# A transformer layer on 8 cores: u's projection in quarters in the opening, attention beside q and g, mixing over positions beside later groups

## The chip, the cores and the metric

The kernel runs on the 8 cores of one Trainium2 chip as one program with eight sets of inputs. Each core computes 1024 of the 8192 tokens (2 samples of 4096) from start to end, with a halo of 128 tokens on either side for keys and values; no core talks to another. The time is the device time in microseconds of the slowest core.

## The reference, cut to what matters

```python
mod = silu(c) @ w_ada + b_ada             # 6 chunks of 2048: shift, scale, gate, for mixer and MLP
h   = x * (1 + scale_mix) + shift_mix
q, k, v, u, g = split(h @ w_in)           # 1024, 256, 256, 1024, 1024 columns
q, k = axial_rope(q), axial_rope(k)
attn = softmax over [keys within 128 positions, 256 context keys, one sink logit]   # 8 heads, 2 kv heads
gm   = gelu(u) * (w_s @ layer_norm(gelu(g)) + b_s)    # w_s: 128x128 over positions, one per group of 128 features
h1   = layer_norm(ALPHA * x + gate_mix * (concat(attn, gm) @ w_out))
y    = layer_norm(ALPHA * h1 + gate_mlp * (relu(modulate(h1) @ w_ff1) ** 2 @ w_ff2))
```

Context keys and values come from `modulate(ctx) @ w_in[:, k and v columns]`, with the constant conditioning.

## The kernel before

All weights lie in HBM as fp32 chunks of 128 partitions x 8192 (a contraction of 2048 by 512 output columns) and are cast to bf16 by the load: 4 MB read, 2 MB written. There are 24 chunks of `w_ada`, 7 of `w_in` (0 and 1: q; 2: k and v; 3 and 4: u; 5 and 6: g), 4 of `w_out`, 16 each of `w_ff1` and `w_ff2`. They go through four slots, `regW0` to `regW3`. The list `WQ` (L245) fixes the order of the loads and the slot of each; POOL's queue issues them in that order and waits before each one until its slot's last content is used up (`used_up`, L260). Small tables and x in token order come over SP's queue. Every engine runs a hand-written list of instructions with semaphores between them; a wait blocks all that stands behind it on its engine. An "ada" is the product of the conditioning vector with one chunk of `w_ada` (64 or 16 small matmuls); chunks 8 to 11 and 20 to 23 are the two gates, which need one more matmul (`gate_row`).

**Opening** (L423 for the loads, L499 for TensorE). In four quarters q of the contraction: load four tiles of x transposed (`XTR`), ada 4+q (scale) and ada q (shift); ScalarE and VectorE make four tiles of h (`HT`); then four of the 16 contraction steps of k/v follow for ten token tiles. Six tiles stay in PSUM banks through all quarters; the other four share one bank and are summed in SBUF (`KVS`) by ScalarE and VectorE. TensorE fills one wait with matmuls without use (`warm`). Then come rope of k, the 256 context tokens (16 tiles in fp32, `CT` to `HCT`, ten by ScalarE and six by VectorE), their keys and values, and the first q group.

**Attention in steps.** 32 pairs (two heads, one token tile each) go through a pipeline that is spread over the projection groups. `step(k)` (L623) on TensorE is: half of a group (8 matmuls), flip of the output of pair k-3, flip of the first p tile of pair k-1, scores of pair k, the other half of the group, p times v of pair k-2, flip of the second p tile of pair k-1. VectorE takes the maxima over 640 columns, ScalarE the exps. The two score tiles of a pair lie in four PSUM banks (`PSD`), p flips in one bank (4), q flips and outputs in another (5), the projection groups in banks 6 and 7. The steps lie beside 15 groups of q, 16 of u and the first 4 of g. Beside q, ScalarE copies the p tiles (L916); beside u and g, VectorE does (L1222).

**u, g and mixing.** In u's 16 groups the weights are stationary and the result is transposed; VectorE copies each (L1298), ScalarE does gelu in pairs, and the result waits in `CAT`. The 16 groups of g (two per token tile) give gelu on ScalarE, statistics on VectorE, a `Sqrt` on ScalarE and a reciprocal on VectorE, then the normalised tile (`z`, GZ). The position mixing of tile t (8 matmuls, two halves, L714) comes two tiles later, and VectorE's `mix_take` (L1316) multiplies it into `CAT`.

**Out and after.** 32 groups `out(n, t)` (n: column chunk, t: token tile), on VectorE three instructions each (`out_take`, L1356: times gate, plus ALPHA times x, statistics), then h is normalised, transposed (`z_flip`, L797) and scaled (`h2_copy`), and the MLP follows in four passes. z flips of the first four tiles come after out(3, 6). The order of banks from out(0, 7) on is a ring of eight (`GROUPS`).

## Time and profile before

| | |
|---|---|
| median of the 3 runs shown | 1623.45 us |
| lowest and highest | 1498.44 and 1674.21 us |
| profiled execution, its time | 1494.44 us |
| its span, slowest core (core 4) | 1492.6 us (cores: 1480.4 to 1492.6) |
| TensorE busy | 1357.9 us, 91% |
| VectorE, ScalarE busy | 648.0 and 337.9 us |
| read from HBM | 311.26 MB |

Engines: PE is TensorE's matmuls, PEld its weight loads, DVE VectorE, ACT ScalarE, POOL GpSimd, SP SyncE. A row of a timeline gives start and length in us, the instruction's line (often a helper's: L456 is the matmul of all projections, L462 a transpose by TensorE, L872 any activation, L1086 any tensor-tensor operation), output<-input by SBUF region or PSUM tile, shapes, count, and in brackets the idle time of the engine before it with what ended it. The length of a matmul row holds the drain of its last one. The stages in which rows are told: opening to 192.1 us, q to 288.5, u to 383.6, g to 453.1, out to 576.7, then the MLP.

### The profile page before, as it was taken

The numbers are of one execution on the slowest core, as the hardware profiler recorded it, in microseconds if no ns is written. First come the engines' busy times: TensorE is split into PE (matmuls) and PEld (weight loads), VectorE is DVE, ScalarE is ACT, GpSimd is POOL, SyncE is SP. The second block draws the span as 40 slices with busy tenths as digits, with TensorE's granted clock in tenths as the row PEclk, the third lists the DMA queues.
The fourth block names the chain that finished last, engine by engine and source line by source line (L and its number), as shares of the span: only waits on it lengthen the run. The fifth ranks groups of instructions, "written<-read, shape, count | busy, mean of one in ns | idle before, by whom it ended". The sixth has DMA issues, their size and how long they took to land.

```text
span 1492.6 us, 21504 instructions; the slowest of 8 cores (1480.4 to 1492.6 us)
## 1 busy us (share of the span) xinstructions
PE 1357.9 (91%) x8102; PEld 655.4 (44%) x8102; DVE 648.0 (43%) x1155; ACT 337.9 (23%) x587; POOL 54.9 (4%) x101
## 2 busy tenths in 40 slices
PE   0345789999999999999999999999999999999996
PEld 0122355665544445444444444444444444444442
DVE  0011466777676665832333222343212343112677
ACT  0100256656562017311000111000111000111332
POOL 2012000000000000000000000000000000000000
PEclk9966899999999999999999999999999999999998
DMA  9999998677769993599324325335234234249222
GB/s 182 203 202 202 211 175 142 120 130 121 190 115 215 220 177 67 93 164 172 79 57 99 71 57 106 64 63 107 57 69 101 57 78 92 57 85 166 89 85 85
DMA packets 23044, 180.02 MB, mean 121 GB/s; under 512 B 3168, under 2 KB 7520, under 8 KB 12448
## 3 DMA queue, kind: packets, MB, share of 16 engines
q0 software_dynamic: 15824, 155.42, 55.3%
q1 hardware_dynamic: 7120, 23.23, 4.6%
q8 instruction: 67, 1.10, 0.3%
q14 instruction: 33, 0.27, 0.1%
HBM read 311.26 MB, written 8.39 MB: 214 GB/s over the span
## 4 chain that ended last, share of the span: by engine, by line
PE 84%; DMA 9%; DVE 2%; issue 2%; ACT 1%; another core or an unknown queue 1%; POOL 0%; DVEq 0%; ACTq 0%; POOLq 0%
PE ps L456 40%; PE psd L456 38%; DMA regW<-w_in 3%; DMA regW<-w_ada 3%; DMA regW<-w_ff 2%; PE ps L462 2%; PE ps L619 1%; PE ps L469 1%; DVE regC L1086 1%; PE psd L598 1%; PE ps L481 0%; ACT regD L872 0%; DVE regD L1086 0%; PE ps L491 0%
## 5 line engine op out<-in xcount | busy, mean ns | idle before, releaser
L456 PE MATMUL ps<-regC,regW 128*128 128x512 bf16 (+1 forms) x1104 | 244.4, 379 | 1.8 <-DVE regC L1091 1.8
L456 PE MATMUL psd<-regC,regW 128*128 128x512 bf16 x1040 | 230.0, 379 | 2.1 <-DMA regW<-w_ff 1.6
L456 PEld LDWEIGHTS ps<-regC,regW 128*128 128x128 bf16 x1104 | 109.0, 99 | 131.4 <-issue 4.5
L456 PEld LDWEIGHTS psd<-regC,regW 128*128 128x128 bf16 x1040 | 101.3, 98 | 125.8 <-issue 4.4
L872 ACT ACTIVATE regD<-psd 128x512 f32<-128x512 f32 x65 | 38.8, 597 | 508.8 <-PE psd L456 508.8
L456 PE MATMUL psd<-regW,regB 128*128 128x512 bf16 x512 | 122.3, 382 | 3.1 <-DMA regW<-w_ff 3.1
L1086 DVE TENSOR_TENSOR regW<-regD 128x512 bf16<-128x512 f32 x64 | 44.3, 692 | 179.7 <-ACT regD L872 179.7
L456 PE MATMUL psd<-regW 128*128 128x512 bf16 x512 | 121.3, 380 | 0.0
L1086 DVE TENSOR_TENSOR regD<-ps,regD 128x512 f32<-128x512 f32 x82 | 56.5, 690 | 136.8 <-PE ps L456 134.8
L872 ACT ACTIVATE regD<-ps 128x512 f32<-128x512 f32 (+1 forms) x95 | 59.8, 629 | 210.5 <-PE ps L456 198.6
L456 PE MATMUL ps<-regW,regB 128*128 128x512 bf16 x448 | 105.8, 379 | 0.0
L456 PE MATMUL ps<-regW 128*128 128x512 bf16 x448 | 105.8, 379 | 0.0
L456 PE MATMUL ps<-regW,regA 128*128 128x512 bf16 x400 | 97.7, 388 | 8.7 <-DVE regD L1086 6.1
L1086 DVE TENSOR_TENSOR regD<-psd,regD 128x512 f32<-128x512 f32 x66 | 45.6, 691 | 117.5 <-PE psd L456 117.4
L456 PE MATMUL psd<-regW,regA 128*128 128x512 bf16 x272 | 71.8, 427 | 23.7 <-DMA regW<-w_in 14.8
L1086 DVE TENSOR_TENSOR regB<-regD 128x512 bf16<-128x512 f32 x48 | 33.2, 692 | 132.2 <-ACT regD L872 132.2
L456 PEld LDWEIGHTS psd<-regW,regB 128*128 128x128 bf16 x512 | 50.2, 98 | 64.5 <-issue 4.9
L456 PEld LDWEIGHTS psd<-regW 128*128 128x128 bf16 x512 | 50.2, 98 | 61.0 <-issue 1.1
L469 PE MATMUL ps<-regW,regC 128*32 128x128 bf16 x512 | 15.1, 303 | 65.0 <-DMA regW<-w_ada 64.1
L1086 DVE TENSOR_TENSOR regA<-regA,regD 128x512 f32<-128x512 f32 x96 | 66.5, 692 | 10.3 <-DVE regD L1086 0.5
L456 PE MATMUL psd<-regW,regC 128*128 128x512 bf16 (+1 forms) x320 | 68.8, 374 | 1.9 <-DVE regC L1086 1.9
L456 PEld LDWEIGHTS ps<-regW 128*128 128x128 bf16 x448 | 43.9, 98 | 52.8
(144 smaller groups left out, 1373.8 us busy)
## 6 DMA issues: line engine op xcount, KB each, us to landing
regW<-w_ff POOLq DMA_DIRECT2D x31, 2048.0 KB, 13.5
regW<-w_ada POOLq DMA_DIRECT2D x23, 2048.0 KB, 24.4
regW<-w_in POOLq DMA_DIRECT2D x7, 2048.0 KB, 18.0
regA<-x_tm SPq DMA_DIRECT2D x8, 1024.0 KB, 24.6
regW<-w_out POOLq DMA_DIRECT2D x4, 2048.0 KB, 19.5
regC<-xT POOLq DMA_DIRECT2D x12, 640.0 KB, 37.3
y<-regA SPq DMA_DIRECT2D x7, 1024.0 KB, 3.9
regB<-xT POOLq DMA_DIRECT2D x4, 640.0 KB, 43.6
```

What stands on the lines that cost most here:

```text
L456: ins = te.matmul(out, lhsT=lhs, rhs=rhs, start=(first and i == 0), stop=(last and i == len(pairs) - 1))
L462: ins = te.transpose(out, src, IDB)
L469: ins = te.matmul(pb[32 * g:32 * g + 32, 0:128].rearrange("p (b j) -> p b j", b=4), lhsT=lhs[:, k, :], rhs=w.rearrange("p (b g j) -> p b g ...
L598: te.matmul(PSD[a][:, 0:384], lhsT=qa, rhs=KT[:, hk, t * 128:(t + 3) * 128], start=True, stop=False)
L619: ins = te.matmul(PSB[5][:, a * 128:(a + 1) * 128], lhsT=PT[(2 * i + a) % 3][:, j * 128:(j + 1) * 128], rhs=vv, start=(j == 0), stop=(j == 4))
L872: return s.activation(out=out, in_=src, func=func, **kw)
L1086: return v.tensor_tensor(out=out, in0=a, in1=b, op=op)
```

## The change

- **Opening.** The loads of each quarter now are ada 4+q, ada q, four xT tiles, a quarter of w_in chunk 2, and a quarter of chunks 3 and 4 each (`UP`, two small buffers, each freed by the parts of the quarter before). After k/v of four token tiles in banks 0 to 3, TensorE makes 22 "parts" a quarter: six k/v tiles and all 16 groups of u, four matmuls each, through banks 4 to 6. VectorE adds each part to fp32 sums in SBUF (in the first quarter ScalarE copies the even ones). u's gelu moves here; `warm` is gone. All context tiles come in one load, after that, and ScalarE does all 16.
- **Attention** lies beside q (15 groups), g (16) and the first four out groups. The score tiles share three banks (one spans banks 0 and 1, one 1 and 2), the scores of a pair wait for both exps of the pair before, and g's groups turn through banks 3, 6 and 7. Beside g, ScalarE copies the second p tile of a pair, after the exps of the next pair; VectorE copies the first.
- **g.** Gelus of two groups together in every second step; 1/sqrt as Ln and Exp on ScalarE, without VectorE's reciprocal. Mixing of tiles 0 to 3 in halves at the start of g steps 5, 7, ... 17 and 18, of tiles 4 to 7 after the first eight groups of the rest of out. VectorE takes a half between its p copy and the maxima of that step.
- **Out.** out(0, 0..3) with attention, then (1, 0..3), (0, 4), (1, 4), (0, 5), ... Adas 10 and 11 with their gate rows, and 17, move into out; 18 and 19 move to after out(3, 4) and (3, 7). z flips come after all out groups. x tiles 0 to 4 are asked for after g, 5 to 7 later; LN1G and LN1B after ada 19. The order of the MLP is the same.

```diff
-        WQ = [("ada", 4, 0), ("ada", 0, 1), ("win", 2, 2), ("ada", 5, 3), ("ada", 1, 0), ("ada", 6, 1), ("ada", 2, 3),
-              ("ada", 7, 0), ("ada", 3, 1), ("win", 0, 3), ("ada", 12, 0), ("win", 1, 1), ("ada", 13, 2), ("ada", 14, 0),
-              ("win", 3, 3), ("ada", 15, 2), ("ada", 16, 0), ("win", 4, 1), ("ada", 8, 2), ("ada", 9, 0), ("win", 5, 3),
-              ("win", 6, 2), ("ada", 10, 0), ("ada", 11, 1), ("ada", 17, 0), ("wout", 0, 1), ("wout", 1, 0), ("ada", 18, 2),
-              ("wout", 2, 1), ("ada", 19, 2), ("wout", 3, 0), ("ff1", 0, 2), ("ff1", 1, 1), ("ada", 20, 0), ("ada", 21, 0),
+        WQ = [("ada", 4, 0), ("ada", 0, 1), ("ada", 5, 0), ("ada", 1, 1), ("ada", 6, 0), ("ada", 2, 1), ("ada", 7, 0), ("ada", 3, 1),
+              ("win", 2, 2), ("raw", 0, 3), ("ctx", 0, 0), ("win", 0, 1), ("ada", 12, 0), ("win", 1, 2), ("ada", 13, 3), ("ada", 14, 0),
+              ("win", 5, 1), ("win", 6, 3), ("ada", 15, 0), ("ada", 8, 2), ("ada", 9, 0), ("ada", 16, 2), ("wout", 0, 0), ("wout", 1, 2),
+              ("ada", 10, 3), ("wout", 2, 1), ("ada", 11, 3), ("ada", 17, 3), ("wout", 3, 0), ("ada", 18, 3), ("ada", 19, 3),
+              ("ff1", 0, 2), ("ff1", 1, 1), ("ada", 20, 0), ("ada", 21, 0), ("ff1", 2, 2), ("ada", 22, 0), ("ff1", 3, 1), ("ada", 23, 0)]
...
+        OUT_ADA = {(0, 6): ("ada", 10), (1, 7): ("gate", 10), (2, 1): ("ada", 11), (2, 3): ("gate", 11), (2, 5): ("ada", 17),
+                   (3, 4): ("ada", 18), (3, 7): ("ada", 19)}
+        SC = [PSS[:, 0:640], PSS[:, 896:1536]]
+        MIX_AT = {5: (0, 0), 7: (0, 1), 9: (1, 0), 11: (1, 1), 13: (2, 0), 15: (2, 1), 17: (3, 0), 18: (3, 1)}
+        OUTS = [(1, 0), (1, 1), (1, 2), (1, 3), (0, 4), (1, 4), (0, 5), (1, 5), (0, 6), (1, 6), (0, 7), (1, 7)]
+        OUTS += [(n, t) for n in (2, 3) for t in range(NT)]
+        OUT_MIX = {nt: (4 + i // 2, i % 2) for i, nt in enumerate(OUTS[:8])}
...
             for q in range(4):
+                load_w("ada", 4 + q)
+                load_w("ada", q)
                 for k in range(4 * q, 4 * q + 4):
                     load_xT(k)
+                load_rows(2, q, wt("win", 2)[:, 4 * q:4 * q + 4, :], d_kv[q].up(0))
...
+                for i in range(2):
+                    if q > 0:
+                        e.wait_ge(*t_part.at(q - 1, 13 + 8 * i))
+                    load_rows(3 + i, q, UP[i], d_up[i].up(q))
...
+                for n in range(NPART):
+                    if n >= 3:
+                        te.wait_ge(*part_taken(q, n - 3))
...
+                    mm(part_bank(q, n), pairs).then_inc(*t_part.up(q, n))
...
+            for gi in range(10):
+                u_gelu(gi)
...
+            for k in range(16):
+                act(HCT[k], CT[:, k, :], AF.Identity, bias=MODCOL[0][:, k, 1:2], scale=MODCOL[1][:, k, 1:2]).then_inc(*s_hct.up(k))
+            for gi in range(10, 16):
+                u_gelu(gi)
...
                 te.wait_ge(*s_qt.at(hk, t))
                 te.wait_ge(*s_kt.at(min(t + 2, NH - 1)))
+                if i > 0:
+                    te.wait_ge(*s_exp.at(2 * i - 1))
                 for a in range(2):
                     h = 4 * hk + 2 * p + a
-                    if i > 0:
-                        te.wait_ge(*s_exp.at(2 * (i - 1) + a))
...
+            for gi in range(18):
+                k = g_step(gi)
+                if gi < 2:
+                    q_copy(1, NT - 2 + gi)
+                if gi % 2 and gi >= 3:
+                    g_rstd((gi - 3) // 2)
+                if k < NP:
+                    exps(k)
+                p_copy(2 * (k - 1) + 1)
+                if gi % 2:
+                    if gi < 16:
+                        g_gelu(gi - 1)
+                        g_gelu(gi)
+                    if gi >= 3:
+                        z((gi - 3) // 2)
...
+            for gi in range(20):
+                k = g_step(gi)
+                idle = MG[(gi + 1) % 3]
+                step_copies(k, True)
+                if gi in BB_AT:
+                    bb_take(BB_AT[gi], idle)
+                elif gi in MIX_AT:
+                    if gi == 5:
+                        v.wait_ge(*v_bb.at(7))
+                    mix_take(*MIX_AT[gi], MIX_BANK[MIX_AT[gi]])
+                step_head(k)
...
+                if gi % 2 and 3 <= gi < 18:
+                    g_bias((gi - 3) // 2)
+                step_tail(k)
+                if gi % 2 == 0 and 2 <= gi < 18:
+                    g_stats(gi // 2 - 1)
+                if gi >= 18:
+                    out_take(0, gi - 18)
...
+            for t in range(2, 4):
                 out_take(0, t)
+            for n, t in OUTS:
+                if n == 3:
+                    break
+                out_take(n, t)
+                out_extra(n, t)
+                if (n, t) in OUT_MIX:
+                    mix_take(*OUT_MIX[n, t], PSB[BANK[("mix",) + OUT_MIX[n, t]]])
```

## Rows read from the trace of the kernel before

**Rows 1.** Stages: length; busy us (count) of PE, PEld, DVE, ACT, POOL; PEclk; DMA; GB/s
```profile
0.00:192.10 192.10, 88.89 (x802) 43.53 (x803) 34.67 (x79) 24.22 (x35) 25.76 (x47) 0.80 0.99 199
192.10:288.50 96.40, 89.57 (x934) 55.69 (x935) 65.59 (x139) 59.30 (x135) 2.23 (x5) 1.00 0.80 144
288.50:383.60 95.10, 94.81 (x944) 58.73 (x942) 71.61 (x175) 55.58 (x105) 3.14 (x7) 1.00 0.75 134
383.60:453.10 69.50, 67.88 (x478) 33.90 (x475) 47.04 (x135) 43.13 (x56) 2.03 (x4) 1.00 0.70 149
453.10:576.70 123.60, 119.20 (x721) 56.60 (x722) 84.22 (x168) 20.53 (x26) 3.17 (x7) 0.99 0.87 179
576.70:1492.60 915.90, 897.52 (x4232) 406.92 (x4232) 344.86 (x462) 135.09 (x235) 18.60 (x34) 0.99 0.44 90
```

**Rows 2.** Timeline of TensorE, opening: start us, us, instruction, [idle before it, releaser]
```profile
28.33 1.90 PE L469 MATMUL ps<-regW,regC 128*32 128x128 bf16 x64 [28.33 <-DMA regW<-w_ada]
...
40.63 1.90 PE L469 MATMUL ps<-regW,regC 128*32 128x128 bf16 x64 [10.40 <-DMA regW<-w_ada]
...
73.83 1.90 PE L469 MATMUL ps<-regW,regC 128*32 128x128 bf16 x64 [5.21 <-DMA regW<-w_ada]
...
180.43 6.40 PE L456 MATMUL psd<-regW,regA 128*128 128x512 bf16 x16 [3.31 <-DMA regW<-w_in]
```

**Rows 3.** Timeline of TensorE, start of the out stage
```profile
456.14 8.55 PE L456 MATMUL psd<-regW,regC 128*128 128x512 bf16 x32 [1.91 <-DVE regC L1086]
...
464.97 7.07 PE L456 MATMUL psd<-regW,regC 128*128 128x512 bf16 x32
```

**Rows 4.** Timeline of VectorE, end of the opening
```profile
165.78 1.28 DVE L1086 TENSOR_TENSOR regD<-ps,regD 128x512 f32<-128x512 f32 x2
...
170.44 0.75 DVE L1086 TENSOR_TENSOR regC<-psd,regA 128x256 f32<-128x256 f32 x2
...
171.96 0.75 DVE L1086 TENSOR_TENSOR regC<-ps,regA 128x256 f32<-128x256 f32 x2
```

**Rows 5.** Timeline of ScalarE, end of the opening
```profile
158.08 4.04 ACT L872 ACTIVATE regC<-regD 128x256 bf16<-128x256 f32 x8 [0.58 <-DMA regD<-ctxT]
```

**Rows 6.** Timeline of all engines, two attention steps of u's stage
```profile
307.83 0.79 ACT L872 ACTIVATE regD<-psd,regD 128x640 bf16<-128x640 f32 x1
...
308.97 0.44 PE L462 MATMUL ps<-regD 128*128 128x128 bf16 x5 [0.20 <-ACT regD L872]
...
309.58 0.49 DVE L1225 COPY regD<-ps 128x640 bf16<-128x640 bf16 x1 [0.42 <-PE ps L462]
...
309.99 1.54 DVE L1232 TENSOR_REDUCE regD<-psd 128x1 f32<-128x640 f32 x2
...
312.00 0.79 ACT L872 ACTIVATE regD<-psd,regD 128x640 bf16<-128x640 f32 x1 [2.42 <-DVE regD L1094]
...
313.68 1.28 ACT L872 ACT_TABLE_LOAD   x1
...
314.97 1.15 ACT L872 ACTIVATE regC<-regA 128x512 bf16<-128x512 f32 x2
```

**Rows 7.** Groups by line and shape, 192 to 577 us: count, busy us, mean ns, idle before
```profile
L872 ACT ACTIVATE regD<-ps 128x640 bf16<-128x640 bf16 x28 | 19.8, 706 | 11.9 <-PE ps L462 11.9
...
L872 ACT ACTIVATE regB<-regB,regD 128x1024 bf16<-128x1024 f32 x8 | 9.9, 1240 | 5.8 <-DVE regD L1094 5.8
```

**Rows 8.** Timeline of VectorE, mixing halves at the start of the out stage
```profile
465.43 1.11 DVE L1094 SCALAR_TENSOR_TENSOR regB<-ps,regD 128x128 f32<-128x128 f32 x4
...
467.43 1.12 DVE L1094 SCALAR_TENSOR_TENSOR regB<-ps,regD 128x128 f32<-128x128 f32 x4
```

**Rows 9.** Timeline of VectorE, out groups that waited for x
```profile
473.99 0.69 DVE L1094 SCALAR_TENSOR_TENSOR regA<-regA,regB 128x512 f32<-128x512 f32 x1 [1.78 <-DMA regA<-x_tm]
...
482.07 0.69 DVE L1094 SCALAR_TENSOR_TENSOR regA<-regA,regB 128x512 f32<-128x512 f32 x1 [6.00 <-DMA regA<-x_tm]
```

**Rows 10.** The page, part 6: DMA issues, size each, median us to landing
```profile
regW<-w_ff POOLq DMA_DIRECT2D x31, 2048.0 KB, 13.5
```

779 lines of the change are left out of this document (331 added, 448 removed).

## The prediction

> **What bounds the kernel now.** I read the table of stages first [rows 1]. In the opening (0 to 192.1 us) the DMA share is 0.99 and TensorE is busy 88.9 us at a mean clock of 0.80: loads set the pace. In the four middle stages (q 96.4, u 95.1, g 69.5, out 123.6 us) TensorE is busy 93 to 99.7%. From the first FF1 group on 915.9 us follow that the change doesn't touch; I keep them. So the idea can pay in one place: u's 256 matmuls move to where TensorE waits for loads. What matters is what the opening, the shared attention steps and the out stage pay for it. For those I read the timelines of the engines stage by stage, below.
>
> **Prices in the opening.** Two weight chunks that follow each other on the queue are used 12.3 us apart (28.33, 40.63); in the 33.2 us to 73.83 two more chunks and four xT tiles land, so a tile is (33.2 - 24.6)/4 = 2.15 us [rows 2]. Sixteen matmuls of 512 columns take 3.46 us at the full clock (32 in 7.07 with the last one's drain) [rows 3], and 6.4 us when TensorE has just waited [rows 2].
>
> **The opening.** Before, w_in chunk 0, the last load it needs, is used at 180.43 [rows 2], and the first attention step starts 11.7 us later, at the stage's end. The change puts two chunks (u's columns, in quarters) ahead of chunk 0: 2 x 12.3 = 24.6 us, so it lands at about 205. On POOL's queue each u piece waits for the u parts of the quarter before, and ada(4+q) stands behind it. A quarter of loads is about 43 us (2.75 chunks and four tiles), a quarter's parts on TensorE 22 x 0.87 = 19 us: these issues still run ahead of the transfers, no cost.
> In the last quarter the vector work decides. kv starts near 173 and costs 6.4 us, then 22 parts come at 0.87 us (four matmuls). VectorE adds a part in 0.64 us and takes a k/v tile in 1.52 us (170.44 to 171.96) [rows 4]. From the eighth part (about 187) it has 14 parts and 7 tiles: 14 x 0.64 + 7 x 1.52 = 19.6 us, done at 207. ScalarE now does all 16 ctx tiles at 0.505 us [rows 5], 8.1 us, and only after u_gelu(9), which waits for part 15 (199): done at 208. Then, estimates from [rows 2, 3, 4]: ctx keys 6.1 us (as many columns as 16 full matmuls, after a wait), ctx values 3.6, q(0,0) 3.5, its rope 2.1, flips and copies between them 3.5: first step at about 226.8, +34.7 us. If the vector work hid behind the loads, +25 would be left; with the low clock through to q(0,0), +42.
>
> **q steps.** The same instructions; the scores now wait for both exps of the step before, but VectorE and ScalarE are ahead there (TensorE busy 93%): 0. If not, 0.4 us in 15 steps, 6 us. **u's stage** is gone: -95.1 us.
>
> **g with attention.** This is the step that costs. TensorE alone needs about 5.5 us a step (u's 95.1 us over 16, less 6 us for the adas and gate rows in it). I follow the loop from exp to exp in [rows 6]. A pair of exps blocks ScalarE for 1.68 us (312.00 to 313.68); the flip of p starts 0.35 us after its exp (307.83 + 0.79, 308.97); VectorE's copy of it 0.61 us later (309.58), and the maxima, 1.54 us, 0.41 us after that. Two things change. The odd p tile is now copied by ScalarE *after* the step's exps, 0.70 us [rows 7], and the next even flip waits for that copy, since both use one bank; the scores stand behind the flip on TensorE. And on odd g steps VectorE takes a mixing half between its p copy and the maxima: 2.0 us from one half to the next (465.43, 467.43), 1.85 net [rows 8].
> Odd step: exps 1.68, small exp 0.2, copy 0.7, flip 0.3, to VectorE and its copy 1.1, mixing 1.85, maxima and minimum 1.85, back to ScalarE 0.2: 7.9 us. Even step, bound on ScalarE itself: exps 1.68, copy 0.65, a table load 1.28, two gelus 1.15 [rows 6], z 1.24 [rows 7], a table load 1.28: 7.3 us. The new Ln and Exp with their loads, about 3 us, fall into the odd step's wait for VectorE, with some 1.8 us to spare: 0; without that cover 3 us in 8 steps. g steps 0 to 4 have no mixing: 6 to 7.5 each. Sum to the end of g's last matmul: 115.5 us against 69.5: +46.0. Bounds: 99 (16 x 5.5 and 11 us of bias rows, mixing, adas and gates on TensorE) and 130.
> What a table switch costs has a rule against it. In the row the gelu starts 0.01 us after a load of 1.28 us, and the load starts as the exps end [rows 6]. The Trainium skill (ScalarE: Activation LUTs, What ACT_TABLE_LOAD costs) states some 2.66 us for every switch, a drain included; by that the 16 loads of the even steps would add 22 us, an estimate from that page. The trace of before doesn't agree, so I go by the row.
>
> **Out.** From g's last matmul to the first FF1, 123.6 us before. After it come now: four out groups (13.8 us) with the rest of attention, 22.8 us; 28 groups x 3.46 = 96.8; eight mixing halves 1.8; five adas and two gate rows 6.8: 128.2. Waits on top:
> - x. It is asked for right after g, as before. Before, VectorE met tile 0 20.9 us after g's end (473.99) and tile 1 29.0 us after it (482.07) [rows 9], and nobody cared. Now out_take(0,0) stands ahead of mix_take(4,0) and (4,1), and out(0,4) needs both. An out group is 2.25 us on VectorE (three instructions of 0.69 with waits), a half 1.95 [rows 8, 9]. After x(1) it has three takes, then two pairs: (4,1) is ready 43 us after g, TensorE at 37.5. With the next pairs (4.2 us on VectorE against 3.7) 8.2 us. Lower bound 0, if x comes sooner; upper 15.
> - Loads by POOL's order. w_out 3 stands behind ada 17, whose slot is free only after ada 11 at out(2,1); with 13.5 us from issue to landing [rows 10] and 12.3 for the second it is 3.5 us late. ada 19 is issued after ada 18 at out(3,4) and used three groups (10.4 us) later: 3.8 us late. ff1 0 stands behind ada 19: 26 us after out(3,4), 11.5 us after TensorE is done with ada 19; LN1G and LN1B, 1 MB each, are asked for just then, +3 of at most 7. A2 and B2, z flips and h2 copies (about 10 us) lie in this wait; if it went, they would be the wait.
> - After a wait the clock is low for a moment: 32 matmuls took 8.55 instead of 7.07 us after 1.91 us idle [rows 3]. Four such waits, partly inside the others: 2 us.
> Sum 128.2 + 8.2 + 3.5 + 3.8 + 14.5 + 2 = 160.2, less about 1 us of overlap: 159. +35.4 us.
>
> **Sum.** 34.7 - 95.1 + 46.0 + 35.4 = +21.0 us, which I round to +20. The profiled execution took 1494.4 us (span 1492.6): 1514 us. The median shown is 1623.45, 129 us above that; the fastest run shown, 1498.44, is the one like it. My number is against 1494.4.
>
> **Rivals.**
> - *TensorE stays the limit in g.* For it: it was in u's stage (94.8 of 95.1 us busy [rows 1]). Against: the order on ScalarE. g is then 99 us, the opening, with less vector work on the path, +28, out +30: 1494 + 28 - 95 + 30 + 30 = 1487. Faster by over 2% needs out's waits halved as well: 1464 or so.
> - *The clock falls in g*, the one that ends clearly slower. TensorE was busy 46% of the opening at a clock of 0.80, 93% of the q stage at 1.00 [rows 1]. In g it has 5.7 us of work in my 7.5, 76%, with a gap in each step. At a clock of 0.75 that work is 7.6 us, and its part of the loop grows: 1.5 to 2 us a step, +28 us: 1542. It decides once the gap in a step passes some 2 us, after which the clock was low at 456.14 [rows 3].
> - *A table switch costs as much again as its load*: two in each even step, 16 x 1.28 = 20 us: 1534. Against it the two entries in [rows 6]. It is what the Trainium skill's page above amounts to.
> - *Loads come in time*: the 22 us of w_out 3, ada 19 and ff1 0 go, h2's 10 us stay: 1502.
> - *The change doesn't do what it says*, u's parts not fitting beside the loads. VectorE adds 22 parts, 14 us, in a quarter of 43 us: they fit; I give it nothing.
>
> **Chances.** My forecast (1495 to 1530), a loop-bound g with late loads: 0.50. TensorE-bound g: 0.15. Clock falls: 0.15. Loads in time: 0.12. Table switch: 0.03. Both savings at once, below 1464.5: 0.05. About 2% is what a measurement of this kernel can tell from no change: below 1464.5 faster, above 1524.3 slower. Slower gets the clock, the switch and a quarter of the forecast: 0.30; faster 0.05; the rest 0.65. Range for 8 in 10: 1478 to 1543, from a TensorE-bound g with some waits gone to the falling clock.
>
> **What would show it.** In the profile after: the first attention step at 220 to 234; ScalarE's ctx tiles ending after 205; g steps of 7 to 8 us, the even flip of p waiting for ScalarE, three or four table loads in two steps; TensorE waiting for VectorE at out(0,4), for w_out before out(3,0), for w_ada after out(3,7), for w_ff before FF1; 916 us from there on. A g step near 5.7 us, or FF1 before 575 us, would make the prediction wrong; so would a granted clock under 0.95 between 227 and 440.

## The result and the profile after

The changed kernel takes 1545.21 us (median of four runs, 1543.9 the fastest). Against the kernel before, the ratio of its times is **1.031, 95% interval 1.029 to 1.033**: slower by 3.1%, some 46 us. I had forecast 1514 us, with 1543 as the upper end of the range, and "within 2%" as the likeliest verdict. The profiled execution spans 1543.4 us on its slowest core, 7, against 1492.6 before. (Some executions of every kernel here run with one die at a lower clock and take up to 1735 us; the ratios leave them out, the medians do not, above all the first one of 1623.45 us and adas_in_g's 1503.7 below.)

The stages, by the same table as [rows 1]: length, busy time (instructions) of TensorE, its weight loads, VectorE, ScalarE and GpSimd, then the granted clock, the DMA engines' share and GB/s.

```profile
0.00:228.60 228.60, 127.56 (x1026) 63.27 (x1027) 76.61 (x138) 41.33 (x65) 29.03 (x52) 0.86 0.98 189
228.60:328.80 100.20, 91.56 (x937) 55.79 (x936) 65.60 (x139) 59.42 (x133) 2.37 (x5) 0.99 0.75 130
328.80:449.80 121.00, 104.14 (x956) 61.70 (x954) 79.13 (x213) 72.79 (x140) 2.38 (x5) 0.94 0.51 88
449.80:628.30 178.50, 137.24 (x928) 67.08 (x925) 105.28 (x231) 32.40 (x44) 5.29 (x10) 0.90 0.73 147
628.30:1543.40 915.10, 898.80 (x4232) 407.33 (x4232) 342.39 (x453) 131.48 (x232) 18.08 (x33) 0.99 0.47 95
```

Row by row: the opening, the q steps, g with attention, the out stage, and the rest. Against [rows 1] the opening has grown by 36.5 us, q by 3.8, u's 95.1 us are gone, g has grown by 51.5 and out by 54.9; the rest is 0.8 shorter. Together +50.8 us. Two columns matter most: the clock, 0.94 in g and 0.90 in out where it was 1.00 and 0.99, and the DMA share, 0.51 in g and 0.73 in out.

TensorE's timeline at the opening's end (start, length, instruction, and the wait before it with its releaser):

```profile
212.14 0.37 PE L501 MATMUL ps<-regD 128*128 128x128 bf16 x2 [5.53 <-ACT regA L846]
212.37 6.32 PE L495 MATMUL pss<-regC,regW 128*128 128x256 bf16 x32
...
228.60 3.31 PE L495 MATMUL ps<-regW,regA 128*128 128x512 bf16 x8
```

TensorE is through with u's parts at 206.5, then waits 5.53 us for ScalarE, takes the context keys at the lower clock (6.32 us) and starts the first attention step at 228.60. ScalarE shows why it was late: it stood 16.7 us until the first sum of u was there, and takes the context tiles behind ten gelus.

```profile
189.16 1.28 ACT L846 ACT_TABLE_LOAD   x1 [16.69 <-DVE regB L1068]
...
201.73 7.96 ACT L846 ACTIVATE regC<-regW,regD 128x256 bf16<-128x256 f32 x16
```

In g, ScalarE's pairs of exps (start of the first one of even, odd and next even step), with what precedes them, and TensorE at the odd steps between:

```profile
370.66 0.79 ACT L846 ACTIVATE regD<-pss,regD 128x640 bf16<-128x640 f32 x1 [4.64 <-DVE regD L1076]
...
379.74 0.79 ACT L846 ACTIVATE regD<-pss,regD 128x640 bf16<-128x640 f32 x1
...
396.39 0.79 ACT L846 ACTIVATE regD<-pss,regD 128x640 bf16<-128x640 f32 x1
...
403.76 0.79 ACT L846 ACTIVATE regD<-pss,regD 128x640 bf16<-128x640 f32 x1 [4.64 <-DVE regD L1076]
...
410.00 1.28 ACT L846 ACT_TABLE_LOAD   x1 [0.47 <-DVE regD L1076]
411.30 0.79 ACT L846 ACTIVATE regD<-pss,regD 128x640 bf16<-128x640 f32 x1
```

```profile
368.18 1.90 PE L520 MATMUL pss<-regW,regD 128*32 128x512 bf16 x16 [1.13 <-DVE regA L1076]
370.01 2.60 PE L495 MATMUL ps<-regW,regA 128*128 128x512 bf16 x8
...
401.27 1.05 PE L520 MATMUL ps<-regW,regD 128*32 128x512 bf16 x16 [1.13 <-DVE regA L1076]
402.25 1.90 PE L495 MATMUL pss<-regW,regA 128*128 128x512 bf16 x8
```

From the odd exps to the even ones it is 9.08 us in the first pair of steps (370.66 to 379.74) and 7.54 in the other (403.76 to 411.30); from even to odd always 7.37. Before both, TensorE waited 1.13 us at the ada for VectorE's mixing products. After the first wait the ada took 1.90 us and eight matmuls 2.60, after the other 1.05 and 1.90: a lower granted clock, 1.55 us. Four of the six adas and gate rows in g show it on this core.

The out stage, the waits of TensorE, then those of VectorE for x; the second of these is behind TensorE's first two, the third behind its third (the gate row):

```profile
491.51 0.58 PE L698 MATMUL pss<-regD,regA 128*128 128x128 bf16 x4 [4.54 <-DVE regB L1068]
...
502.61 6.25 PE L495 MATMUL ps<-regW,regC 128*128 128x512 bf16 x16 [10.52 <-DVE regC L1068]
...
553.18 1.10 PE L530 MATMUL pss<-regD 128*128 128x512 f32 x2 [2.38 <-DVE regD L1106]
...
574.22 6.29 PE L495 MATMUL ps<-regW,regC 128*128 128x512 bf16 x16 [4.97 <-DMA regW<-w_out]
...
613.32 1.90 PE L508 MATMUL pss<-regW,regD 128*32 128x128 bf16 x64 [7.52 <-DMA regW<-w_ada]
...
628.27 6.57 PE L495 MATMUL pss<-regC,regW 128*128 128x512 bf16 x16 [8.41 <-DMA regW<-w_ff]
```

```profile
474.02 0.69 DVE L1076 SCALAR_TENSOR_TENSOR regA<-regA,regB 128x512 f32<-128x512 f32 x1 [1.55 <-DMA regA<-x_tm]
...
489.17 0.69 DVE L1076 SCALAR_TENSOR_TENSOR regA<-regA,regB 128x512 f32<-128x512 f32 x1 [13.07 <-DMA regA<-x_tm]
...
543.33 0.69 DVE L1076 SCALAR_TENSOR_TENSOR regA<-regA,regB 128x512 f32<-128x512 f32 x1 [10.60 <-DMA regA<-x_tm]
```

Every place that I had named is there. x tile 1 comes 24 us after g's end, but tile 2 only 39 us after it: VectorE stands 13.07 us, and the mixing of tiles 4 and 5 and out(0,4) stand behind it. Groups behind a long wait take 6.25 to 6.57 us and not 3.6. What POOL asked for at the start of the out stage, in the kernel before and in the changed one:

```profile
453.62 0.53 POOL L412 DMA_DIRECT2D regW<-w_ada  x1 [6.92 <-PE psd L456]
```

```profile
450.29 0.53 POOL L448 DMA_DIRECT2D regW<-w_ada  x1 [14.96 <-PE pss L495]
450.81 0.54 POOL L448 DMA_DIRECT2D regW<-w_out  x1
```

Before, the next chunk followed 33 us later (486.39); now a second one follows at once. By the trace's landings, tile 2 was there 31.5 us after g's end before, and 39.3 us after it now.

### The profile page after: what moved, and what is told of

It is laid out like the page before. It is cut to its first block, busy times and chain, and to the rows that moved or that the text cites. A ratio compares the mean times of both kernels' runs of the same rounds, so it can differ in the third digit from the quotient of the medians.

```text
span 1543.4 us, 21594 instructions; the slowest of 8 cores (1531.0 to 1543.4 us)
## 1 busy us (share of the span) xinstructions
PE 1359.3 (88%) x8070; PEld 655.2 (42%) x8070; DVE 669.0 (43%) x1172; ACT 337.4 (22%) x612; POOL 57.2 (4%) x104
## 4 chain that ended last, share of the span: by engine, by line
PE 70%; DMA 19%; DVE 4%; issue 3%; ACT 2%; POOL 0%; SPq 0%; DVEq 0%; ACTq 0%; POOLq 0%
PE ps L495 34%; PE pss L495 31%; DMA regW<-w_ada 5%; DMA regW<-w_ff 4%; DMA regW<-w_in 3%; DMA regA<-x_tm 3%; DMA regD<-gln_bT 2%; DMA regW<-w_out 2%; ACT regD L846 2%; PE ps L501 2%; DVE regD L1199 1%; DVE regC L1068 1%; DVE regA L1076 1%; PE ps L508 1%; PE ps L634 1%
## 5 line engine op out<-in xcount | busy, mean ns | idle before, releaser
L495 PE MATMUL pss<-regC,regW 128*128 128x512 bf16 (+1 forms) x1072 | 240.3, 383 | 10.2 <-DMA regW<-w_ff 10.2
L495 PE MATMUL ps<-regC,regW 128*128 128x512 bf16 x1072 | 238.2, 379 | 0.0
L495 PEld LDWEIGHTS pss<-regC,regW 128*128 128x128 bf16 x1072 | 106.4, 100 | 138.1 <-issue 17.1
L495 PE MATMUL pss<-regW 128*128 128x512 bf16 x512 | 120.9, 379 | 0.0
L495 PE MATMUL pss<-regW,regB 128*128 128x512 bf16 x512 | 120.9, 379 | 0.0
L1068 DVE TENSOR_TENSOR regD<-pss,regD 128x512 f32<-128x512 f32 x67 | 46.2, 690 | 105.6 <-PE pss L495 105.6
L495 PE MATMUL ps<-regW,regC 128*128 128x512 bf16 x272 | 66.6, 402 | 15.5 <-DVE regC L1068 10.5
L495 PEld LDWEIGHTS pss<-regW,regB 128*128 128x128 bf16 x512 | 50.2, 98 | 60.4
L495 PEld LDWEIGHTS pss<-regW 128*128 128x128 bf16 x512 | 50.1, 98 | 60.4
L495 PEld LDWEIGHTS ps<-regW,regA 128*128 128x128 bf16 x512 | 49.2, 100 | 56.0 <-issue 9.7
## 6 DMA issues: line engine op xcount, KB each, us to landing
regW<-w_ff POOLq DMA_DIRECT2D x31, 2048.0 KB, 13.1
```

The source lines that it names most:

```text
L495: ins = te.matmul(out, lhsT=lhs, rhs=rhs, start=(first and i == 0), stop=(last and i == len(pairs) - 1))
L1068: return v.tensor_tensor(out=out, in0=a, in1=b, op=op)
```

## Experiments

A stage is read on one core whose clock is not held down (below): from the first step's q flip to the last q rope (q), to the first out group (g), to FF1 (out). The changed kernel's core 7 has 228.2 us for the first step, then 100.3, 121.9 and 177.9. The letter is the chip; runs of one letter can be laid beside one another. Each row is one core of one profile, unless it gives a range. Within one profile the out stage differs by 4 to 16 us among cores that are not held down (changed kernel 168.4 to 179.3, load_order 174.0 to 179.6, x_first 153.9 to 161.5, early_loads 159.6 to 164.0), so a few us between two rows of that column say nothing.

| run | chip | median us | ratio to before (95%) | first step | q | g | out |
|---|---|---|---|---|---|---|---|
| x_first | A | 1534.1 | 1.0286 (1.0263 to 1.0309) | 222 | 99 to 101 | 119 to 122 | 154 to 162 |
| load_order | A | 1547.4 | 1.0376 (1.0321 to 1.0432) | 222.1 | 100.6 | 121.9 | 179.6 |
| ada_even | A | 1546.4 | 1.0370 (1.0328 to 1.0413) | 221.7 | 100.2 | 116.5 | 170 to 186 |
| ctx_first | A | 1534.4 | 1.0288 (1.0265 to 1.0310) | 216.5 | 99.7 | 121.6 | 177.0 |
| changed_again | B | 1544.1 | 1.0312 (1.0291 to 1.0334) | 225.9 | 100.5 | 121.7 | 179.0 |
| mix_late | B | 1537.7 | 1.0270 (1.0250 to 1.0290) | 226.7 | 99.5 | 110.6 | 181.5 |
| p_on_vector | B | 1531.9 | 1.0232 (1.0214 to 1.0250) | 227.4 | 99.0 | 107.7 | 182.3 |
| no_gelu_table | B | 1530.2 | 1.0215 (1.0195 to 1.0236) | 225.8 | 99.4 | 106.7 | 179.4 |
| ada_behind | A | 1539.0 | 1.0325 (1.0274 to 1.0377) | 221.6 | 100.5 | 113.8 | 178.2 |
| early_loads | A | 1536.6 | 1.0298 (1.0222 to 1.0374) | 222.0 | 100.5 | 121.7 | 164.0 |
| no_u_loads | A | 1526.5 | 1.0249 (1.0202 to 1.0297) | 211.1 | 100.7 | 121.8 | 177.2 |
| all_parts | A | 1519.7 | 1.0156 (1.0098 to 1.0214) | 215.6 | 100.7 | 106.1 | 159.8 |
| three_adas_unloaded | A | 1517.2 | 1.0156 (1.0136 to 1.0175) | 222.9 | 99.0 | 121.9 | 152.2 |
| adas_in_g | A | 1503.7 | 0.9996 (0.9983 to 1.0009) | 218.6 | 100.3 | 112.6 | 140.8 |
| z_sooner | C | 1484.9 | 0.9953 (0.9937 to 0.9968) | 218.9 | 99.1 | 112.6 | 136.6 |
| z_sooner_p_sooner | C | 1495.0 | 1.0027 (1.0017 to 1.0037) | 218.6 | 99.9 | 122.6 | 136.9 |

**A warning first.** On chip A, many an execution of a changed kernel had a pair of neighbouring cores at a clock of 0.80 through a whole stage. In x_first's profiled execution, the slowest core, 4, is one of them: 1532.0 us at a mean clock of 0.946, where core 7 took 1513.2 at 0.968. Below, the q stage of its core 4 and of its core 7:

```profile
223.00:333.00 110.00, 105.98 (x927) 63.39 (x928) 65.48 (x139) 59.23 (x133) 2.12 (x4) 0.80 0.73 119
```

```profile
223.00:322.00 99.00, 90.29 (x935) 55.50 (x936) 65.58 (x139) 59.39 (x133) 2.35 (x5) 1.00 0.75 132
```

The same instructions take 110 us there and 99 here. Such a pair adds 10 to 20 us to the time of the slowest core. Of the 37 executions of variants on chip A that enter the ratios, 14 had one or more: all three of x_first, three of four of all_parts, two of four of ada_even, ada_behind and early_loads, none of ctx_first, three_adas_unloaded and adas_in_g. None of the kernel before on the same chip had one, none of seven of the changed kernel on others. x_first's 1534 us hides that its other cores were through in 1512 to 1522, while adas_in_g's ratio leaves out two such executions (1514.9 and 1516.0 us). So stages, not times, carry the verdicts here; the ratios of most rows of chip A are pulled up by such pairs.

**changed_again.** The changed kernel once more.

> The changed kernel itself, so that the stages of the runs beside it are read on one chip. Every theory expects what was measured: a ratio to the kernel before of 1.029 to 1.033, g of some 122 us from the last rope of q to the first out group (core 7 of the changed kernel: 328.5 to 450.4), out of 170 to 178 us from there to FF1. A ratio outside 1.02 to 1.04 would say that differences of 10 us between jobs mean nothing.

Ratio 1.0312, g 121.7, out 179.0: from the first step on, the slowest cores' stages on different chips compare to 1 or 2 us.

### The out stage

**x_first.**

```diff
+                if (kind, i) == ("ada", 10):
+                    e.wait_ge(*d_xt[3].at(0))
                 load_w(kind, i)
```

> Of the changed kernel, POOL asks for ada 10 and w_out 2 only once x tile 3 has landed. In the changed kernel's trace VectorE stood 13.07 us at out_take(0,2) for x tile 2 while those two chunks (4 MB, issued 0.7 and 1.2 us after g's end) were on the way, and TensorE then waited 4.5 us at mix(5,1) and 10.5 us at out(0,4), whose 16 matmuls took 6.25 us. Theory (x is late because two weight chunks share the transfers with it): x tile 3 is there by 25 us after g's end, out(0,4) starts 14 us earlier, its group takes 3.5 us, and some 1.5 us of waits at (0,5) and (0,6) come in from VectorE's 4.1 us for an out tile and a mixing half against TensorE's 3.7: -15 us, FF1 15 us earlier. Rival A (VectorE's own work ahead of mixing of tile 4 holds out(0,4)): -2 to -5 us. Rival B (ada 10 and w_out 2 are then late): TensorE waits for w_ada after out(0,6) or for w_out at out(2,0), and the gain is below 5 us.

x tile 3 has landed by 14.7 us after g's end (439.8 on core 7), when POOL goes on; the waits at mix(5,1) and out(0,4) are gone, two of 0.67 us stand where they were forecast. POOL's issue, then TensorE:

```profile
454.46 0.53 POOL L448 DMA_DIRECT2D regW<-w_ada  x1 [28.94 <-DMA regA<-x_tm]
```

```profile
485.50 3.61 PE L497 MATMUL ps<-regW,regC 128*128 128x512 bf16 x16 [0.67 <-DVE regC L1070]
...
579.81 1.90 PE L510 MATMUL pss<-regW,regD 128*32 128x128 bf16 x64 [3.79 <-DMA regW<-w_ada]
...
594.25 6.49 PE L497 MATMUL pss<-regC,regW 128*128 128x512 bf16 x16 [8.21 <-DMA regW<-w_ff]
```

The stage is 154 to 162 us on six cores, against 168 to 179 for the changed kernel: 17 us less by the medians, 24 on core 7, by the theory's mechanism and a little more than its 15. The chunks and tiles show how they meet: in the changed kernel tile 1 and ada 10, asked for 0.1 us apart (450.2 and 450.3), landed together (473.9 and 474.1), and so did tile 2 and w_out 2 (450.7 and 450.8, then 489.1 and 489.3). The Trainium skill (Trainium Kernel Development and Optimization, Key Constraints) says that what SP's and POOL's queues ask for runs on the same 16 DMA engines and interleaves; by that, weight chunks asked for beside x take their share of these engines and delay it. The trace agrees: tile 2 at 39 us with them, tile 3 by 15 without. Rivals A and B fall. The late loads of w_out 3, ada 19 and ff1 0 remain.

**load_order.**

```diff
-  ("ada", 11, 3), ("ada", 17, 3), ("wout", 3, 0), ("ada", 18, 3), ("ada", 19, 3), ("ff1", 0, 2), ("ff1", 1, 1),
+  ("ada", 11, 3), ("wout", 3, 0), ("ada", 17, 3), ("ff1", 0, 2), ("ada", 18, 3), ("ff1", 1, 1), ("ada", 19, 3),
```

> Of the changed kernel, POOL's order alone: w_out 3 ahead of ada 17, ff1 0 ahead of ada 18, ff1 1 ahead of ada 19. In the changed kernel TensorE waits 5.0 us for w_out 3 (and its next group takes 6.3 instead of 3.5 us), 7.5 us for ada 19, and 8.4 us before FF1 for ff1 0, of which VectorE and ScalarE fill 4.3 with h2 tiles. Theory (these three stand behind issues that wait for TensorE): w_out 3's wait and its slow group go (-7.8), ada 19 travels alone and is some 3 us late instead of 7.5 (-4.5), FF1 then follows h2 about 9 us after ada 19 (-4): about -16 us. Rival A (the transfers themselves are too slow, not their place in the queue): w_out 3, ada 19 and ff1 0 are awaited as before, 0 to -4 us. Rival B (only ff1 0 gains, ada 19's chain of vector work sets FF1): -4 us.

Nothing came of it: 179.6 us, rival A. The wait for w_out 3 went, others grew, at the gate row of ada 11 (5.72 us for 2.38) and at ada 19 (11.62 for 7.52):

```profile
552.58 2.04 PE L530 MATMUL pss<-regD 128*128 128x512 f32 x2 [5.72 <-DVE regD L1106]
...
612.87 1.90 PE L508 MATMUL pss<-regW,regD 128*32 128x128 bf16 x64 [11.62 <-DMA regW<-w_ada]
```

**early_loads.** With x_first, and ada 18 and 19 used sooner from other slots:

```diff
+  ("ada", 11, 3), ("wout", 3, 0), ("ada", 18, 2), ("ada", 17, 3), ("ff1", 0, 2), ("ada", 19, 3), ("ff1", 1, 1),
...
+  OUT_ADA = {..., (2, 5): ("ada", 18), (2, 7): ("ada", 17), (3, 4): ("ada", 19)}
```

> The changed kernel with x ahead of ada 10 and w_out 2, as in the run that did this alone (out stage 154 to 161 us instead of 170 to 178), and with the late loads asked for sooner: w_out 3 behind ada 11, ada 18 in the slot of w_out 1 and used after out(2,5), ada 17 after (2,7), ada 19 after (3,4), ff1 0 behind ada 17. Changing POOL's order alone had given nothing: w_out 3's wait went, but ada 19, in a slot that is free only after out(3,4), then took 21 us and was awaited 11.6 us. Theory (what matters is how long before its use the slot of ada 19 comes free, 18 us being too little): no wait for w_out 3, ada 19 or ff1 0 over 1 us, FF1 8 to 10 us after the last out group and not 22; out stage 122 to 132 us behind four groups of attention, say 130 to 140 in all, -30 to -37 us against the changed kernel. Rival A (the transfers are simply at their limit there): a new wait of 5 us or more at ada 17, 18 or ff1 0, and -16 to -22 us. Rival B (vector work on h2 sets FF1): -25 us.

164.0 us, no better than x_first alone: rival A again, with new waits of 7.7 us at the gate row, 3.8 and 4.2 us at ada 17 and 19. Two orders, the same sum. In that half of the stage the DMA engines have no idle time. Below, 20 us from 520 us on (DMA share is the last but one column, 1.03); the next two slices of 20 us have 1.01:

```profile
520.00:540.00 20.00, 11.20 (x55) 4.47 (x54) 11.03 (x17) 0.00 (x0) 0.53 (x1) 0.81 1.03 184
```

**three_adas_unloaded.** x_first, without the loads of ada 17, 18 and 19; their matmuls read what lies in the slot, so its result is wrong.

```diff
+                if kind == "ada" and 17 <= i <= 19:
+                    continue
```

> The changed kernel with x ahead of ada 10 and w_out 2, and the loads of ada 17, 18 and 19 left out: their matmuls, takes and places stay, with what lies in the slot (so that part of the modulation is wrong). In the runs so far the out stage was 154 to 161 us with x first, whatever order the later chunks were asked for in, with the DMA engines' share at 1.0 from 50 us behind g's end on and some 28 MB to bring from g's end to FF1 (x 8, w_out 4, ada 10, LN 2, ff1 4); g's DMA share was 0.51. Theory (the out stage is as long as its transfers: at 170 to 200 MB per ms 6.3 MB take 31 to 37 us, of which TensorE's own 128 us let some 25 to 30 be saved): out stage 128 to 135 us. Rival A (places in the queue and slots, not the volume: only ada 19's wait and what stands behind it go): 145 to 150 us. Rival B (vector work or TensorE's clock sets the stage): above 150.

152.2 us (149.0 to 152.4 over the cores): some 5 to 10 us off x_first and far from the theory's 128 to 135. It lies at the border of rivals A (145 to 150) and B (above 150), so volume alone was not the limit. What is left is B's kind, vector work and the clock behind it:

```profile
527.39 0.69 DVE L1080 SCALAR_TENSOR_TENSOR regA<-regA,regB 128x512 f32<-128x512 f32 x1 [16.51 <-DMA regA<-x_tm]
```

```profile
537.24 2.05 PE L534 MATMUL pss<-regD 128*128 128x512 f32 x2 [7.52 <-DVE regD L1110]
539.08 8.71 PE L499 MATMUL ps<-regW,regC 128*128 128x512 bf16 x32
...
584.48 1.08 PE L512 MATMUL pss<-regW,regD 128*32 128x128 bf16 x64
596.01 5.78 PE L499 MATMUL pss<-regC,regW 128*128 128x512 bf16 x16 [6.77 <-ACT regC L850]
```

VectorE stood 16.5 us for x tile 7, which is asked for only after v_cat(7,1), and the copy for gate row 11 stood behind it: 7.5 us, and 1.6 for the clock. And from the last ada to FF1 10.4 us pass with A2, B2, z flips and h2 tiles: the rival term of my own prediction ("if it went, they would be the wait").

**adas_in_g** follows from both. g has half of its transfer time free, so ada 10 and 11 and their gate rows go there, adas into even steps, gate rows behind the odd groups; with x first, ctx tiles first and p copies on VectorE (below).

```diff
-        G_ADA = {3: 15, 5: 8, 9: 9, 13: 16}
-        G_GATE = {7: 8, 11: 9}
+        G_ADA = {2: 15, 4: 8, 6: 9, 8: 10, 10: 11, 12: 16}
+        G_GATE = {5: 8, 7: 9, 9: 10, 11: 11}
...
+        OUT_ADA = {(0, 5): ("ada", 17), (2, 1): ("ada", 18), (3, 1): ("ada", 19)}
```

> The changed kernel with x ahead of w_out 2, ctx tiles ahead of u's gelus, odd p copies of g on VectorE, and six adas (15, 8, 9, 10, 11, 16) and four gate rows in g, where the DMA share was 0.51, so that 4 MB less are left for the out stage (three adas instead of five). Theory (transfers set the out stage, g's loop has room for two more adas of 1.05 us and two gate rows): opening -5.5 us, g 108 to 112 us, out stage 135 to 145 us: about 1487 to 1495 us, 0.995 to 1.00 of the kernel before. Rival A (volume is not what binds): out stage 154 to 161, 1505 to 1510 us, 1.01. Rival B (slots 0 and 2 in g: an ada every second step is late, waits for w_ada in g or for w_out 0 at its end): g 120 us and over, 1500 or more. A pair of cores whose granted clock stays at 0.81 for a stretch adds some 15 us in any case.

The theory holds in its parts: first step -4.3 us against the run beside it, g 112.6, out 140.8 (136.8 to 141.9 over the cores), executions of 1491.2 to 1492.6 us, ratio 0.9996. This takes back the whole 3.1%. Whether the moved bytes or the moved gate rows, which no longer wait behind x tile 7, did more in the out stage it does not tell.

**z_sooner.** The first z flips and h2 tiles between out(3,6) and out(3,7), as the kernel before had them.

```diff
-        GROUPS += [("ztr", 0, kk) for kk in range(8)]
+            if (n, t) == (3, 6):
+                GROUPS += [("ztr", 0, kk) for kk in range(8)]
```

> adas_in_g again, with the first z flips and h2 tiles between out(3,6) and out(3,7) as in the kernel before, which is possible since ada 19 is used after out(3,1) there. In adas_in_g TensorE waited 7.6 us for ScalarE's h2 tiles ahead of FF1 and the first FF1 group took 5.2 us. Theory (the moved ada 18 and 19 had taken h2's cover away): this wait goes to under 1.5 us and the group takes 3.6, -6 to -8 us: 1484 to 1486 us, 0.995 of the kernel before. Rival A (ff1 0 is not there yet, its load having been hidden behind that wait): a wait for w_ff of 4 us or more, -2 to -3 us. Rival B (the three takes of tiles 4 to 6 and the h2 tiles queue up on VectorE): a wait for VectorE at out(3,7) or FF1, -3 us.

1484.9 us, ratio 0.9953 (0.9937 to 0.9968): **the only version whose interval lies below the kernel before**, by 6 us of 1491. That is half a per cent, well inside the 2% from which I call a change of this kernel faster, so it is no gain to speak of. The theory's wait ahead of FF1 went from 7.59 to 0.51 us; 1.89 us for ScalarE came in ahead of out(3,7). Its stages (core 3), to be laid beside [rows 1]:

```profile
0.00:219.30 219.30, 126.00 (x1026) 62.80 (x1026) 76.67 (x138) 40.93 (x65) 28.80 (x52) 0.87 0.99 194
219.30:318.30 99.00, 90.31 (x935) 55.48 (x936) 65.55 (x139) 59.44 (x133) 2.37 (x5) 1.00 0.77 139
318.30:430.60 112.30, 102.27 (x1003) 61.25 (x1001) 87.72 (x233) 64.11 (x125) 3.44 (x7) 1.00 0.73 133
430.60:567.20 136.60, 127.95 (x880) 63.32 (x877) 100.88 (x221) 26.58 (x38) 3.70 (x7) 0.98 0.89 191
567.20:1482.70 915.50, 897.56 (x4232) 407.10 (x4232) 345.01 (x462) 135.20 (x235) 18.62 (x34) 0.99 0.44 90
```

### The g stage

**ada_behind.** The adas and gate rows move from `mid()`, ahead of the group's second eight matmuls, to `before_pv()`, behind them, in the same step.

> Of the changed kernel, the adas and gate rows of the g stage stay in their odd steps but come behind the second eight matmuls of the group, not ahead of them, so that TensorE has work while VectorE empties the mixing bank. In the changed kernel TensorE waits 1.1 to 1.2 us there; where the granted clock then is low (ada 8 in 1.90 us, eight matmuls in 2.5 to 3.0 us) the even exps follow the odd ones after 9.0 to 9.3 us, in the one such step at the full clock (ada 9 in 1.05 us) after 7.5 us. Theory (the g stage lost its last 8 us to the clock that fell behind these waits, the loop of 7.4 and 7.5 us being what I had predicted): granted clock in g 0.99 to 1.00, pairs of 14.2 to 14.9 us, g 122 to 111 to 113 us, and no more. Rival A (the wait itself is the loss and the clock only colour): 5 waits of 1.1 us, g 116 us. Rival B (the order on TensorE doesn't matter, another wait takes the place of this one, with the clock down as before): g 120 to 122.

The theory, 0.8 us above its range: granted clock 1.00 where it was 0.94 in the same stretch, steps of 7.4 and 7.5 us, g 113.8. Below, the whole g stage of ada_behind, then of the changed kernel's core 7 and core 4:

```profile
322.10:435.90 113.80, 98.83 (x973) 60.33 (x971) 79.63 (x214) 72.60 (x140) 2.77 (x6) 1.00 0.54 93
```

```profile
328.50:450.40 121.90, 105.04 (x973) 62.57 (x970) 80.03 (x214) 73.09 (x140) 2.75 (x6) 0.94 0.51 88
```

```profile
326.20:445.10 118.90, 102.03 (x973) 62.01 (x971) 80.10 (x214) 72.85 (x140) 2.85 (x6) 0.97 0.55 90
```

So the loop was 14.9 us a pair of steps, 1.5 more where the clock fell, and on the slowest core of the changed kernel it fell in four pairs. The same program prices the clock by itself: cores 4 and 5, where it fell twice, are through g in 118.9 and 118.6 us, and in ctx_first, whose g is the same, cores 3 and 7, where it fell once, in 117.2. That is some 1.5 us each time, 6 us for four. The other 2 us that ada_behind takes off are mostly waits: the step with the first ada, at the full clock in both, falls from 8.4 to 7.2 us, as rival A would have it, while the one with ada 9 stays at 7.5.

**ada_even.** `G_ADA = {4: 15, 6: 8, 10: 9, 14: 16}`, `G_GATE = {8: 8, 12: 9}`.

> Of the changed kernel, the adas and gate rows of the g stage move from odd steps (3, 5, 7, 9, 11, 13), where they wait until VectorE has emptied the mixing bank, to the even step behind each. In the changed kernel a pair of g steps takes 16.4 us from exp to exp, and the loop goes: exps of the even step, ScalarE's p copy, flip, VectorE's copy of it and four mixing products, TensorE's ada, 8.3 us of its matmuls up to the even scores, maxima, a table load of 1.28 us. Theory (that the ada waits behind mixing puts VectorE's mixing into TensorE's part of the loop): a pair falls to 14.5 us, TensorE's waits of 1.1 us at the adas and gate rows go, and g gets 10 to 12 us shorter, 121 to 110 us. Rival A (the loop is ScalarE's and VectorE's alone, as I had predicted: odd 7.9, even 7.3 us, adas beside it): 0 to -2 us. Rival B (the even steps, which hold two table loads, two gelus and a z, get longer by the ada, 1.1 us each): +5 us.

g 116.3 to 119.0, not 110. The steps take 7.1 and 7.8 us, 14.9 a pair as in ada_behind: the clock is back but for one to three falls a core (0.96 to 0.99), the loop is no shorter, and one step of 9.4 to 11.0 us waits up to 2.5 us for an ada that is now wanted at another moment. The theory that mixing lay in TensorE's part of the loop falls; what it had seen was the clock. The time did not fall: the out stage was 170 to 186 us, and two of four executions had a pair of slow cores.

**mix_late.** As ada_even, with `step_head(k)` ahead of `mix_take(...)`.

> Of the changed kernel, adas and gate rows in the even g steps, as in the run before that did this alone, and VectorE takes a mixing half (1.85 us) after the score maxima of the step, not ahead of them. Moving the adas alone brought g from 122 to 117 us, not to 110: pairs without an ada took 14.9 to 15.1 us, with even exps 7.1 us ahead of odd ones, which is the chain I had predicted (exps, ScalarE's copy, flip, VectorE's copy, mixing, maxima). Theory (VectorE's mixing ahead of the maxima sets the odd steps): even to odd exps 5.3 to 5.8 us, a pair 13 to 13.5 us, g 105 to 108 us, -14 to -17 us against the changed kernel. Rival A (TensorE's matmuls set a pair: 5.5 us a step with its adas beside): the odd exps come earlier and the even ones do not, 0 to -2 us against the adas alone, g 115 to 117. Rival B (TensorE's next group waits for the mixing bank, now emptied later): a wait of over 1 us ahead of each even group, g 122.

g 110.6. Even to odd exps 5.9 us, as expected (7.4 in the changed kernel, 7.1 in ada_even), but odd to even 7.9: of 1.5 us won in the one, 0.4 are lost in the other. The clock is 1.00. Between the theory (105 to 108) and rival A.

**p_on_vector.**

```diff
                 step_tail(k)
+                if 0 <= k - 1 < NP:
+                    p_copy(2 * (k - 1) + 1)
```

> Of the changed kernel, the odd p tiles of g's steps are copied by VectorE at the end of the step instead of by ScalarE behind the next exps. Theory (the flip of the even p tile waits for that copy, and it is on the loop once in a pair): TensorE's waits of 1.0 to 1.3 us for ScalarE at this flip go, 0.7 us a pair of steps come off, g 4 to 7 us shorter, since the other flip of a pair stands behind 8.3 us of TensorE's own work. Rival A (VectorE is as full as ScalarE: 0.5 us more in each step, and the copy waits for p times v): g 0 to 4 us longer. Rival B (both flips of a pair are on the loop): -11 us.

g 107.7, 14 us less, twice the theory and past rival B, for two reasons: even to odd exps went from 7.4 to 6.3 us (1.1, since ScalarE's wait for the flip goes too, not only its 0.7), and the clock stayed at 1.00, which is worth the 6 us of ada_behind. Odd to even stayed at 7.5. TensorE still waits at the adas as before (1.09 us at ada 9, 390.74); only the wait at the flip is gone.

**no_gelu_table.** `act(GG..., AF.Identity)` in `g_gelu`: g is left without its gelu, so the result is wrong, and all 14 table loads of the stage go.

> Of the changed kernel, the gelu of g is replaced by a plain copy through the same activation instruction (so g is not activated), which needs no other table: the 14 to 16 table loads of the g stage go, and nothing else. Theory (the loop holds the load that brings the exponential back, 1.28 us between maxima and exps, once in a pair; the other lies beside TensorE's 8.3 us): -9 to -10 us, g 122 to 112. Rival A (my prediction: even steps are set by ScalarE itself, both loads on the loop): -18 to -20 us, g 103. Rival B (a switch costs about twice its load): -20 us or more, and ScalarE's entries behind a former load start over 1.28 us earlier, beyond what the load took. Rival C (ScalarE is nowhere on the loop): 0.

g 106.7, 15 us less, between theory and rival A. By steps: the step with the gelus (odd to even exps) goes from 7.5 to 6.3 us, the other stays at 7.4. That is 1.2 us a pair, one load of 1.28 us, seven times; the other 6 or 7 us are the clock again, at 1.00 here. So one of the two loads is on the loop, as the theory has it, and ScalarE's chain is not what sets that step. Rival B falls: no entry starts later than the 1.28 us. In the trace of the changed kernel a load of 1.28 us starts at 410.00 and the exp stands at 411.30; by the Trainium skill (ScalarE: Activation LUTs, What ACT_TABLE_LOAD costs) a switch is 2.66 us with a drain. By that, an estimate from that page, it would have been some 1.4 us more a switch than these rows show; the rows decide.

**z_sooner_p_sooner.** The odd p copy ahead of the divisors and the gate addition on VectorE.

> As the one beside it, and VectorE copies the odd p tile of a g step right behind the score maxima, ahead of the divisors, the gate addition and the scaling of outputs. In adas_in_g TensorE waited 1.45 us in each odd step for this copy (at its next even flip), the steps being 7.4 and 7.5 us. Theory (that copy is on the loop in both steps, 1.0 to 1.5 us of small work ahead of it): steps of 6.3 to 6.8 us from gi 4 to 12, g 112 to 104 us, 1476 to 1479 us, 0.99 of the kernel before. Rival A (VectorE then waits for TensorE's flip in the even step, where it comes last): even steps unchanged, -4 us against the run beside it. Rival B (scaling of outputs comes later and holds the o flips): 0.

A miss in direction: g 122.6 against 112.6, steps of 8.1 and 8.8 us where they were 7.4 and 7.5. The wait of 1.45 us that I had read as one for the p copy is in front of the next group's first eight matmuls, whose bank the gate addition frees (z_sooner):

```profile
375.12 1.89 PE L497 MATMUL ps<-regW,regA 128*128 128x512 bf16 x8 [1.45 <-DVE regD L1077]
```

In this run VectorE, then TensorE:

```profile
370.65 0.49 DVE L1201 COPY regD<-ps 128x640 bf16<-128x640 bf16 x1 [1.63 <-PE ps L503]
```

```profile
372.09 0.38 PE L700 MATMUL ps<-regD,regA 128*128 128x128 bf16 x4 [1.62 <-DVE regD L1115]
...
380.63 1.89 PE L497 MATMUL ps<-regW,regA 128*128 128x512 bf16 x8 [1.84 <-DVE regD L1077]
```

Here VectorE stands 1.63 us at the p copy until TensorE's flip is done, the wait that rival A had named, and what is behind it comes later: the mixing at 372.09 waits 1.62 us for the copy of the ada's result out of its bank, and in the other step the gate addition is late and the wait is 1.84 us. Rival A had its wait right and its price, a smaller gain, wrong. The wait's operation and tile have to be looked up (L1077 is the addition, L1073 in adas_in_g), not only the engine that it is for.

### The opening

**ctx_first.** The 16 `HCT` activations ahead of all `u_gelu`, small copies between them.

> Of the changed kernel, ScalarE takes the 16 ctx tiles (7.96 us) ahead of all gelus of u, which it does behind them, between its small copies. In the changed kernel ScalarE stands idle for 16.7 us up to 189.2, takes ten gelus until 201.6 with gaps of 0.6 to 1.5 us, then ctx tiles until 209.6, and TensorE waits 5.5 us for it before ctx keys (212.37), with the matmuls behind it at the lower clock (6.32 us for 32 of 256 columns). Theory (ctx tiles stand behind gelus that nobody needs there): ctx keys start at about 206.8 when TensorE is through with u's parts, -5.5 us, -7 with the clock. Rival A (ctx comes late: it is asked for behind u's last rows and lands only about 200): ScalarE waits for the DMA and ctx tiles end at 208 to 209, -1 us. Rival B (w_in chunk 0, which lands behind ctx, is the limit for q(0,0)): a wait for w_in ahead of q(0,0) and at most -2 us.

TensorE's wait ahead of the context keys is 1.7 us, not 5.5, and the first step is at 216.5 where the runs beside it have 221.7 to 222.5: -5.5 us, the theory.

**no_u_loads.** `load_rows(3 + i, q, ...)` only for q == 0; the later quarters multiply what lies there, so u is wrong.

> Of the changed kernel, the rows of w_in for u are loaded for the first quarter only; the later quarters multiply what lies there (so u is wrong), with the same matmuls, vector work and waits. Theory (my opening: two chunks more to load, 24.6 us, and about 10 us of vector work behind them): three quarters of the chunks, 18.4 us of transfers, go; the kv group of the last quarter starts 15 to 18 us earlier and the first attention step 14 to 18 us earlier. Rival A (TensorE and VectorE, not loads, set the opening since u was added: 22 parts of a quarter and VectorE's additions): 0 to -5 us. Rival B (every quarter waits for ada's chain, which the loads of adas pace): -18 us at kv but under -10 at the first step, since ctx and w_in chunk 0 are late.

The last quarter's k/v starts at 159.4 where ada_behind has 170.1, the first step is at 211.1 against 221.6: -10.5 us, less than the theory's 14 to 18 and more than rival A's 0 to 5, and 51.5 to 51.7 us from k/v to the first step in both. So the vector work behind the loads costs what it did, and of 18.4 us of transfers 10.5 are on the path; the rest of the quarter is TensorE's and VectorE's (kv there waited 4.03 us for ScalarE's h tile, not for a load).

**all_parts.** x_first, early_loads, ctx_first, ada_even, mix_late and p_on_vector at once.

> The changed kernel with all of it: x ahead of ada 10 and w_out 2, the late loads sooner, ctx tiles ahead of u's gelus, adas and gates of g in even steps, mixing behind the maxima, odd p copies on VectorE. Theory (the waits are separate, each gain is had in full until TensorE sets the g stage at some 6 us a step): opening -5.5, g 122 to 98 to 102 us, out -33 us: -58 us, 1485 us where the changed kernel has 1544, 0.99 of the kernel before. Rival A (what g gains, the loads of w_out, ada and x give back, since they are asked for at g's end): -35 us, 1.01 to 1.02. Rival B (VectorE becomes the bound of g with both p copies and mixing): g 108 us, -48 us.

1503.2 us in the one execution without a slow pair of cores, 1519.7 in the other three. That one is 41 us below the changed kernel's 1544, between rival A (35) and rival B (48). The opening gives what it gave alone; g is 106.1 (pairs of 13.5 us), only 1.6 below p_on_vector alone and not the theory's 98 to 102; the out stage stays at 160, as early_loads had shown.

## Why the prediction was wrong

The sum, term by term, against the profiled execution (predicted, measured, us):

| step | predicted | measured |
|---|---|---|
| opening | +34.7 | +36.5 |
| q steps | 0 | +3.8 |
| u's stage | -95.1 | -95.1 |
| g with attention | +46.0 | +51.5 |
| out stage | +35.4 | +54.9 |
| rest | 0 | -0.8 |
| sum | +21.0 | +50.8 |

**Opening, right in its end and its total.** First step predicted at 226.8, seen at 228.6. ScalarE's context tiles end late (209.6, I had 208), TensorE waits for them. The split was not right: no_u_loads takes 18.4 us of transfers away and gains 10.5, so less of u's loads is on the path than my 24.6 us, and more of the quarters' own work. That the total came out within 2 us is in part luck.

**q, missed by 3.8 us.** "0. If not, 0.4 us in 15 steps, 6 us." The lower bound of 0 was taken; 1.4 us are the first eight matmuls at the lower clock (3.3 us, not 1.9). The rest was not tried.

**g: the size of the loop right, one half of its mechanism and the clock missed.** I had 7.9 and 7.3 us, 15.2 a pair; at the full clock it is 14.9. The half with the mixing is the chain that I had: taking ScalarE's copy or the mixing out of it shortens it by 1.1 and 1.2 us (p_on_vector, and mix_late against ada_even). The other half, 7.3 us "bound on ScalarE itself", is not: the copy's going leaves it at 7.5, both table loads' going takes one of them off, 1.2 us, and ScalarE waits for VectorE's maxima in it (0.47 us at 410.00). Its size was luck. On top come 6 us of clock, my rival with 0.15, whose threshold was wrong: "it decides once the gap in a step passes some 2 us". The gaps in these steps are 1.1 to 1.3 us, two in a step with an ada, and the clock fell. The sign that I had set for it, under 0.95 from 227 to 440, would not have caught it: that stretch has 0.96, g alone 0.94. I had also taken the adas to run beside the loop; they wait for VectorE to empty the mixing bank, which cost some 2 us. Ln and Exp brought no loads (14 loads in 16 steps, all for the gelus and back), at no cost to the sum.

**Out: the failed step.** I had waits of 8.2 (x and VectorE), 3.5 (w_out 3), 3.8 (ada 19) and 14.5 (ff1 0 and LN), and 2 for the clock. Measured: 15.1 at mix(5,1) and out(0,4), 2.4 at the gate row, 5.0, 7.5, 13.1 from ada 19's end to FF1, 2.9 in the attention steps; and the clock, in the groups behind waits, 2.7 + 2.7 + 0.8. The largest error is x, 8.2 us for 15.1 and its slow group: "after x(1) it has three takes" assumed tiles 2 and 3 at hand, as they nearly were in the kernel before (landed 31.5 and 34.4 us after g's end). But there one weight chunk was asked for beside them; here w_out 2 follows ada 10 by half a microsecond, and tile 2 is 8 us later. x_first shows the whole wait, with all that hangs on it, to be worth 17 to 24 us. All the waits that I had named are there, all but the one ahead of FF1 longer, and the gate row's, behind x tile 7, was not named. With three adas more than before in the stage, a chunk asked for alone took 17 to 22 us to land (ada 19: 595.9 to 613.2), the second of two 29 to 31 (w_out 3: 544.9 to 573.9). I had gone by 13.5 and 25.8, from [rows 10], a row of less busy stretches. The same page of the kernel before has a row of the out stage's own loads:

```profile
regW<-w_out POOLq DMA_DIRECT2D x4, 2048.0 KB, 19.5
```

I had also put these waits down to places in POOL's order; two other orders gave nothing. What helped was to ask in another stage.

**Range and chances.** The case that came is my own forecast's mechanism with its unknowns all at the upper end, plus a part of the clock rival. I had added these as alternatives; they go together, since the groups behind most waits run at the lower clock. The 0.30 for slower was too low. The table switch that costs as much again as its load (0.03) did not come; nor did loads in time, nor a TensorE-bound g.

## What to carry to other kernels

When a stage that kept TensorE busy is removed, list what else it carried: here adas, their loads and the time for them. They move to stages that are full, while the stage that the change makes long (g) leaves half of its DMA time unused: POOL stands there until a slot is used up. Price transfers by rows from a stretch as busy as the new one, ask for what is needed next before what is needed later, on whichever queue, and count for each wait of a microsecond on TensorE also the slower matmuls behind it. And removing several waits in one loop is not additive: the first one that goes brings the clock back. Where the same program runs on eight cores, compare them before running anything: here those with fewer falls of the clock gave its price.

## What was not expected of the hardware

- Behind a wait of 1.13 us, with one of 1.27 at the flip before it, the granted clock was lower in four pairs of steps of the slowest core (ada 1.90 us for 1.05), in others not (401.27), and on other cores in two. Taking away about 1 us of gap in any of four ways (ada_behind, p_on_vector, mix_late, no_gelu_table) gave a clock of 1.00 all through g; in p_on_vector and no_gelu_table the wait at the ada was still there. Which of the gaps decides stays open.
- Two neighbouring cores held 0.80 to 0.81 for some 160 us, in one execution and not in the next: from the end of the opening in x_first and ada_even (110 us for a stage of 99), from the out stage on in early_loads and all_parts. It came in most executions of some variants on one chip, in none of the kernel before there, and once on chip C (z_sooner_p_sooner, 1519 us). It begins some 8 us behind a wait of TensorE (core 4 of x_first: 5.54 us until 207.2, then 0.81 from 215; core 0 of early_loads: 3.95 until 556.4, from 565; core 0 of all_parts: 4.49 until 512.5, from 520), but most such waits are not followed by it; what sets it off was not found.
- The same opening reaches the first step at 222 us on chip A, 226 on B and 228 in the first profile: its loads come at another pace.
